# Turning cached pages on TensorE: sixteen float32 matmuls per pair of jobs against eight pass-through turns

## The chip, the cores and the metric

The kernel runs on one core of a Trainium2 chip. Five engines of that core work side by side and meet through semaphores: TensorE (PE, with its weight loads shown apart as PEld), VectorE (DVE), ScalarE (ACT), GpSimd (POOL) and SyncE (SP), which here issues nearly all transfers. TensorE writes into eight PSUM banks of 128 partitions x 512 float32; VectorE and ScalarE bring results from there to SBUF. The metric is the device time of one execution in microseconds; a change is told by the median of several runs.

## The reference

The program is one inference step of a decoder layer: a prompt of 1024 tokens and eight sequences of which each adds one token to 512 cached ones. One projection of 3344 columns feeds four head groups (FoX attention, NSA attention, pooling, memory attention), and their results go through a gate and an output projection. What matters here is the compression of the NSA group: blocks of 64 cached rows of 64 values are flattened to 4096 values, sent through a hidden layer of 256 with SiLU, and come back as one row of 64. It is done for keys (kind 0) and for values (kind 1), for two groups (g), for the 16 blocks of the prompt and the 8 x 8 blocks of the cached pages.

```python
def nsa_compress(rows, pe, w1, w2):
    B, L, G, dh = rows.shape
    nb = L // NSA_BLOCK
    blk = rows.reshape(B, nb, NSA_BLOCK, G, dh) + pe[:, None, :].astype(rows.dtype)
    flat = jnp.transpose(blk, (0, 1, 3, 2, 4)).reshape(B, nb, G, NSA_BLOCK * dh)
    hid = jax.nn.silu(jnp.einsum('bngf,fe->bnge', flat, w1))
    return jnp.einsum('bnge,ed->bngd', hid, w2)
```

```python
    nsa_past = c_nsa_kv[page_table].reshape(DB, past, 4, G_NSA, HEAD_DIM)
...
    k_cmp = nsa_compress(rows[:, :, 0], pe[0], w1[0], w2[0])
    v_cmp = nsa_compress(rows[:, :, 1], pe[1], w1[1], w2[1])
```

## The kernel before

The work on every engine follows one list, `STEPS`, written out by hand. Each entry is a step and a number; every engine walks the list in that order and issues its own part, and the engines wait for one another by semaphores alone. So the place of an entry sets what stands ahead of what in every queue.

The projection is cut into 31 tiles of 128 columns (`TILES`). Tile m is step `project` m, or three steps `chunk` 3m, 3m+1, 3m+2, each a third of the tokens (24 matmuls of 128x344: eight slices, three passes each, high and low halves of a float32 product, L658 to L660; the memory tiles, 3, 4, 6 and 7, have 24 of 128x256 in all). SyncE loads a tile's weights into `WR` (`load_w`, L2294), GpSimd splits them into `WH` and `WL` (L2151, L2153) once the tile two before is through, TensorE multiplies, and step `take` m brings the banks to SBUF, ScalarE the lower 64 partitions and VectorE the upper. `natural` m transposes a taken tile into token-major layout (L744 to L754).

The cached pages come in as sixteen jobs, `pair` 0 to 7 for the keys and 8 to 15 for the values, one per sequence and kind. SyncE loads a sequence's four pages as two slots (`load_pair`, L2298 and L2315): the 128 partitions of a slot are two pages x 64 pairs of rows, and its columns are the row of the pair r (0 or 1), the group g and the value. TensorE turns the slots into one bank (`pair_job`, L874), and one engine copies the bank into `FT`, the tile that the compression reads (part of the buffer `OB`): ScalarE for even jobs (in its helper `copy`, L1280), VectorE for odd ones (L1829). Even jobs own bank 6 and odd ones bank 7 together with the `natural` steps, so that the next job of a bank waits until the copy of the last is done (`job_a`, `job_d`). In `FT` a partition is r x 64 + value, and neighbouring row pairs lie 161 columns apart, so each copy writes with a stride. Before, each job made eight matmuls, each of a 128x64 piece of a slot against the float32 identity:

```python
for g in range(2):
    for r in range(2):
        last = mm(out[r * DH:(r + 1) * DH, (2 * g + a) * P:(2 * g + a + 1) * P],
                  pair_slot(q)[:, r, g * DH:(g + 1) * DH], ident[:, :], start=True, stop=True)
```

The trace shows two records for each of them.

`compress` 0 and 1 (L900) are 64 matmuls each, again two records for each; ScalarE then makes the SiLU (L1475) and signals `s_hs`. The first compression uses the banks of tile 16, which therefore waits for `s_hs`. `gather` is the copy of the prompt's own rows into `FT`.

Of the kernel before, what the change touches and what calls it, by code (L numbers as in the profile page):

```python
# [29 lines left out]
P = 128  # L30
# [115 lines left out]
def key_parts(nk):  # L146
# [19 lines left out]
         ("project", 16), ("pair", 10), ("pair", 11), ("natural", 15), ("take", 16),  # L166
         ("project", 17), ("pair", 12), ("pair", 13), ("pair", 14), ("pair", 15), ("take", 17),
# [68 lines left out]
def build(nc, x_p, x_s, c_fox, c_lf, c_nsa, st_win, st_pool, c_mem, ptab, mem_p, norm_g, w_in, b_f, pe_, w1,  # L236
# [3 lines left out]
    with ExitStack() as ctx:  # L240
# [23 lines left out]
        XT = sb("XT", [P, TT])  # L264
        NAT = sb("NAT", [P, NQ * 512])
        VW = sb("VW", [P, NQ * P])
# [138 lines left out]
        def pair_slot(q):  # L405


            if q < 12:
                where = NAT[:, 1024 + q * 256:1024 + (q + 1) * 256]
            elif q < 16:  # L410
                where = PP[:, (q - 8) * 256:(q - 7) * 256]
            elif 20 <= q < 28:
                where = NAT[:, (q - 20) * 512 + 256:(q - 19) * 512]
            else:
                where = VW[:, q % 4 * 256:(q % 4 + 1) * 256]
            return where.rearrange("p (r c) -> p r c", r=2)
# [19 lines left out]
        def ft_cols(n):  # L436

            return FT[:, :, R_PROMPT:R_ALL].rearrange("p j (g b n) -> p b g n j", g=2, b=NB)[:, n]

# [172 lines left out]
        def _(pe):  # L612
# [253 lines left out]
            def pair_job(n, kind):  # L866
# [3 lines left out]
                for a in range(2):  # L870
                    q = 16 * kind + 2 * n + a
                    for g in range(2):
                        for r in range(2):
                            last = mm(out[r * DH:(r + 1) * DH, (2 * g + a) * P:(2 * g + a + 1) * P],  # L874
                                      pair_slot(q)[:, r, g * DH:(g + 1) * DH], ident[:, :], start=True, stop=True)
# [309 lines left out]
            for step, n in STEPS:  # L1185
# [8 lines left out]
                elif step == "project":  # L1194
                    if n == 3:
                        pe.wait_ge(s_lo, 22)
                    if n in (16, 19):
                        pe.wait_ge(s_hs, 1 if n == 16 else 2)
                    project(n)
                elif step == "chunk":  # L1200
                    if n == 33:
                        pe.wait_ge(s_fD, mark["forget", 1][1])
                    if n == 60:
                        pe.wait_ge(s_fA, mark["natural", 18][0])
                        pe.wait_ge(s_fD, mark["compressed", 1][1])
# [53 lines left out]
        def _(act):  # L1259
# [174 lines left out]
            for step, n in STEPS:  # L1434
# [13 lines left out]
                elif step == "pair" and n % 2 == 0:  # L1448
# [3 lines left out]
                    done(copy(ft_cols(n % 8), out.rearrange("p (g n j) -> p g n j", g=2, n=8)))  # L1452
# [103 lines left out]
        def _(dve):  # L1556
# [248 lines left out]
            for step, n in STEPS:  # L1805
# [19 lines left out]
                elif step == "pair" and n % 2 == 1:  # L1825
# [3 lines left out]
                    done(v.tensor_copy(ft_cols(n % 8), out.rearrange("p (g n j) -> p g n j", g=2, n=8)))  # L1829
# [770 lines left out]
```

## Time and profile before

| what | value |
|---|---|
| median of 3 runs | 770.23 us (769.89 to 773.74) |
| the profiled execution | 772.12 us, span 770.4 us, mean granted clock 0.990 |
| TensorE busy | 726.8 us, 94% of the span |
| VectorE, ScalarE, GpSimd busy | 363.6, 273.6, 180.8 us |
| the job matmuls, L874 | 256 records, busy 15.9 us (9.8 + 3.9 + 2.2) |
| the job copies on VectorE, L1829 | 8, mean 1127 ns |

The span is the time from the first to the last instruction of one execution that the hardware profiler took; the time of that execution is 1.7 us more. A busy TensorE is not one at its peak. "Idle before" names what released an engine that had waited.

### The profile page before, as it was taken

The page shows a single profiled execution, that of the slowest core. Times are in us where ns is not written, and L with a number is a line of the kernel's source. Part 1 is how long each engine was busy: PE and PEld are TensorE (multiplying, and loading weights), DVE is VectorE, ACT ScalarE, POOL GpSimd, SP SyncE. Part 2 cuts the span into 40 slices and gives each one's busy share as a digit, 9 for nine tenths or more (in the row PEclk, how much of TensorE's full clock was granted, in tenths as well). Part 3 has the DMA queues.
Part 4 walks back from the last instruction along what each step waited for, and adds up shares of the span by engine and source line. Part 5 has one row for each costly group of instructions (what it writes and reads, how often), then busy time and mean ns, then how long its engine had stood idle before and what let it go on. Part 6 is the DMA issues. An engine that isn't in the chain of part 4 may idle for free.

```text
span 770.4 us, 15324 instructions
## 1 busy us (share of the span) xinstructions
PE 726.8 (94%) x5804; PEld 628.5 (82%) x5804; DVE 363.6 (47%) x738; ACT 273.6 (36%) x616; POOL 180.8 (23%) x186
## 2 busy tenths in 40 slices
PE   4999999998999999999999999999899999999995
PEld 2999967996778999899966776899788889877773
DVE  5742265415772301222557777469632237533344
ACT  7422355223673302211155677511122226211211
POOL 5046660143120420320231222325302220000000
PEclk9999999999999999999999999999999999999998
DMA  8414210352403556122410000022335687565521
GB/s 285 128 52 128 46 42 5 83 162 89 191 2 116 169 162 175 38 69 69 138 43 4 2 2 2 1 54 77 97 107 157 192 228 216 170 193 190 180 86 58
DMA packets 101737, 81.00 MB, mean 105 GB/s; under 512 B 9998, under 2 KB 95261, under 8 KB 101594
## 3 DMA queue, kind: packets, MB, share of 16 engines
q1 hardware_dynamic: 101664, 80.04, 34.6%
q8 instruction: 46, 0.75, 0.4%
q14 instruction: 25, 0.20, 0.1%
q10 hardware_dynamic: 2, 0.00, 0.0%
HBM read 70.39 MB, written 13.87 MB: 109 GB/s over the span
## 4 chain that ended last, share of the span: by engine, by line
PE 76%; SPq 7%; ACT 4%; issue 4%; DVE 4%; DMA 3%; POOL 2%; POOLq 0%; ACTq 0%; DVEq 0%
PE PS L658 16%; PE PS L660 15%; PE PS L659 15%; PE PS L835 6%; PE PS L789 5%; PE PS L900 5%; PE PS L811 4%; SPq L2315 2%; SPq L2298 2%; SPq L2456 2%; ACT PP L1382 1%; DVE PP L1671 1%; PE PS L1125 1%; DMA PP<-in_state_nsa_win 1%; PE PS L839 1%
## 5 line engine op out<-in xcount | busy, mean ns | idle before, releaser
L658 PE MATMUL PS<-HH,WH 128*128 128x344 f32 (+1 forms) x752 | 257.6, 343 | 3.5 <-DVE OB L1949 1.5
L660 PE MATMUL PS<-HH,WL 128*128 128x344 f32 (+1 forms) x752 | 252.5, 336 | 0.0
L659 PE MATMUL PS<-HL,WH 128*128 128x344 f32 (+1 forms) x752 | 252.2, 335 | 0.0
L658 PEld LDWEIGHTS PS<-HH,WH 128*128 128x128 f32 x752 | 143.5, 191 | 14.9 <-issue 4.2
L660 PEld LDWEIGHTS PS<-HH,WL 128*128 128x128 f32 x752 | 143.6, 191 | 5.8
L659 PEld LDWEIGHTS PS<-HL,WH 128*128 128x128 f32 x752 | 143.7, 191 | 5.5
L2151 POOL TENSOR_TENSOR WH<-WR,onesc 128x1024 fp32r<-128x1024 f32 x31 | 60.9, 1965 | 321.2 <-PE PS L660 198.8
L2153 POOL TENSOR_TENSOR WL<-WR,WH 128x1024 fp32r<-128x1024 f32 x31 | 76.7, 2473 | 2.4
L1392 ACT ACTIVATE PP<-PP,stat 128x640 f32<-128x640 f32 (+4 forms) x60 | 52.9, 887 | 13.5 <-DVE stat L1671 13.5
L1280 ACT ACTIVATE AUG<-PS 128x512 f32<-128x512 f32 (+3 forms) x73 | 43.1, 592 | 27.7 <-PE PS L811 27.6
L1726 DVE COPY AUG<-PS 128x512 f32<-128x512 f32 (+2 forms) x64 | 40.2, 643 | 25.1 <-PE PS L811 25.0
L811 PE MATMUL PS<-identr,PR 128*128 128x128 f32 x472 | 49.5, 250 | 2.7 <-DVE AUG L1726 1.2
L835 PEld LDWEIGHTS PS<-AUG,NAT 128*64 128x64 f32 x640 | 34.9, 136 | 18.2 <-issue 12.1
L835 PE MATMUL PS<-AUG,NAT 128*64 128x128 f32 (+1 forms) x640 | 45.9, 289 | 3.7 <-ACT AUG L1280 2.9
L789 PE MATMUL PS<-AUG 64*128 64x512 f32 (+2 forms) x216 | 44.2, 523 | 4.6 <-DVE stat L1671 2.5
L811 PEld LDWEIGHTS PS<-identr,PR 128*128 128x128 f32 x472 | 43.5, 140 | 4.2 <-DVE AUG L1726 1.9
L1280 ACT ACTIVATE NAT<-PS 128x512 f32<-128x512 f32 (+1 forms) x37 | 20.8, 563 | 61.1 <-PE PS L754 26.3
L1547 ACT ACTIVATE WR<-PP 128x1024 f32<-128x1024 f32 (+1 forms) x9 | 9.5, 1059 | 82.8 <-DVE PP L2116 75.6
L1987 DVE COPY NAT<-PS 128x512 f32<-128x512 f32 x16 | 11.1, 691 | 54.2 <-PE PS L1033 54.2
L1671 DVE CUSTOM_DVE_ANT_0 PP<-PS,OB 128x512 f32<-128x512 f32 (+7 forms) x48 | 29.6, 664 | 14.0 <-PE PS L789 13.1
L900 PE MATMUL PS<-OB,PP 128*128 128x161 f32 x256 | 35.5, 300 | 0.0
L900 PEld LDWEIGHTS PS<-OB,PP 128*128 128x128 f32 x256 | 35.2, 189 | 0.1
(373 smaller groups left out, 939.2 us busy)
## 6 DMA issues: line engine op xcount, KB each, us to landing
WR<-in_w_in SPq DMA_DIRECT2D x26, 512.0 KB, 4.8
PP<-in_nsa_w SPq DMA_DIRECT2D x16, 512.0 KB, 4.3
OB<-in_x_prompt SPq DMA_DIRECT2D x8, 512.0 KB, 4.9
out<-NAT SPq DMA_DIRECT2D x2, 2048.0 KB, 7.8
PP<-in_cache_fox_kv SPq DMA_DIRECT2D x32, 128.0 KB, 2.2
WR<-in_x_prompt SPq DMA_DIRECT2D x8, 512.0 KB, 4.2
out<-PP SPq DMA_DIRECT2D x8, 512.0 KB, 2.9
out<-in_state_nsa_win SPq DMA_DIRECT2D x1, 4088.0 KB
```

Source lines behind the costliest of these rows:

```text
L658: mm(out, lhs[0], rhs[0], start=(k == 0), stop=False)
L659: mm(out, lhs[0], rhs[1], start=False, stop=False)
L660: return mm(out, lhs[1], rhs[0], start=False, stop=(k == KC - 1))
L789: last = mm(bk(score_bank(u, e) + (skip + c) // 4)[:, at:at + n * P], q[r, i * P:(i + 1) * P], k[e][r, (k0 + c) * P:(k0 + c + n) * P], sta ...
L811: last = tr(bk(turn_bank(u, g))[:, (f - f0) * P:(f - f0 + 1) * P].bitcast(F32R), PPR[:, p0:p0 + P], identr[:, :])
L835: mm(bk(bank)[e * DH:(e + 1) * DH, c], v, p_, start=(b == 0), stop=(b == (1 if what == "mem" else nk - 1)))
L900: last = mm(bk(3 * kind + e)[:, 0:R_ALL + 1], w1s[:, n % 4, jj, e * P:(e + 1) * P], FT[:, j, :], start=(j == 0), stop=(j == NJ - 1))
L1280: return act1(out, in_, ACT.Copy)
L1392: last = act1(PP[:, c:c + nk * P], PP[:, c:c + nk * P], ACT.Exp, bias=stat[:, k:k + 1], scale=-1.0, accum_out=stat[:, 16 + k:17 + k])
L1726: v.tensor_copy(turned_p(u - 1, f, n), bk(turn_bank(u - 1, g))[:, 0:n * P]).then_inc(s_cD, 1)
L2151: g.tensor_tensor(hi_, WR[:, s, :, :], ones, ALU.mult).then_inc(s_wcp, 1)
L2153: g.tensor_tensor(lo_, WR[:, s, :, :], hi_.bitcast(F32), ALU.subtract).then_inc(s_split, 1)
```

## The change

Three things change. A job now turns each row pair member of a slot, all 128 columns of both groups at once, by one pass-through transpose against `identr` (four a job), so that the bank holds partitions g x 64 + value. Since `FT` wants r x 64 + value, the copy becomes four of 64x256, one for each r and g, two of which cross from one half of the partitions to the other. And in `STEPS`, tiles 16 and 17 go from `project` to three `chunk` steps, and the jobs stand between the thirds. `NATR`, `VWR` and `PPR` are the same bytes as `NAT`, `VW` and `PP` under the type that the pass-through takes.

```diff
-         ("project", 16), ("pair", 10), ("pair", 11), ("natural", 15), ("take", 16),
-         ("project", 17), ("pair", 12), ("pair", 13), ("pair", 14), ("pair", 15), ("take", 17),
+         ("chunk", 48), ("pair", 10), ("pair", 11), ("chunk", 49), ("chunk", 50), ("natural", 15), ("take", 16),
+         ("chunk", 51), ("pair", 12), ("pair", 13), ("chunk", 52), ("chunk", 53), ("pair", 14), ("pair", 15), ("take", 17),
...
+        def ft_part(n, r, g):
+
+            return ft_cols(n)[r * DH:(r + 1) * DH, g]
+
+        def turned_pair(out, r, g):
+
+            return out[g * DH:(g + 1) * DH, r * 256:(r + 1) * 256].rearrange("p (n j) -> p n j", n=8)
...
-                    for g in range(2):
-                        for r in range(2):
-                            last = mm(out[r * DH:(r + 1) * DH, (2 * g + a) * P:(2 * g + a + 1) * P],
-                                      pair_slot(q)[:, r, g * DH:(g + 1) * DH], ident[:, :], start=True, stop=True)
+                    for r in range(2):
+                        last = tr(out[:, (2 * r + a) * P:(2 * r + a + 1) * P].bitcast(F32R),
+                                  pair_slot(q, NATR, PPR, VWR)[:, r, :], identr[:, :])
...
-                    if n in (16, 19):
-                        pe.wait_ge(s_hs, 1 if n == 16 else 2)
+                    if n == 19:
+                        pe.wait_ge(s_hs, 2)
...
+                    if n == 48:
+                        pe.wait_ge(s_hs, 1)
...
-                    done(copy(ft_cols(n % 8), out.rearrange("p (g n j) -> p g n j", g=2, n=8)))
+                    for r in range(2):
+                        for h in range(2):
+                            last = copy(ft_part(n % 8, r, h), turned_pair(out, r, h))
+                    done(last)
...
-                    done(v.tensor_copy(ft_cols(n % 8), out.rearrange("p (g n j) -> p g n j", g=2, n=8)))
+                    for r in range(2):
+                        for h in range(2):
+                            last = v.tensor_copy(ft_part(n % 8, r, h), turned_pair(out, r, h))
+                    done(last)
```

On TensorE, around the end of tile 16, the order before was this: the last matmul of the tile, jobs 10 and 11 (each waits for its pages, `s_pair`, and for the copy that frees its bank, `s_fA` or `s_fD`), the transposes of tile 15 (L754), and the first matmul of tile 17.

```order
L660 MATMUL PS<-HH,WL 128x344
L874 MATMUL PS<-ident,NAT 64x128 [waits s_pair2,s_fA]
L874 MATMUL PS<-ident,NAT 64x128 x7
L874 MATMUL PS<-ident,NAT 64x128 [waits s_pair3,s_fD]
L874 MATMUL PS<-ident,NAT 64x128 x7
L754 MATMUL PS<-identr,XTR 128x128 [waits s_fA,s_evd,s_eva]
L754 MATMUL PS<-identr,XTR 128x128 x3
L754 MATMUL PS<-identr,XTR 128x128 [waits s_fD]
L754 MATMUL PS<-identr,XTR 128x128 x3
L658 MATMUL PS<-HH,WH 128x344 [waits s_evd,s_eva,s_split]
```

Now jobs 10 and 11 stand behind the first third of tile 16 (48 matmuls of it lie between the two pieces; all lines below are numbered some ten higher).

```order
L670 MATMUL PS<-HH,WL 128x344
L883 MATMUL PS<-identr,NATR 128x128 [waits s_pair2,s_fA]
L883 MATMUL PS<-identr,NATR 128x128 x3
L883 MATMUL PS<-identr,NATR 128x128 [waits s_pair3,s_fD]
L883 MATMUL PS<-identr,NATR 128x128 x3
L668 MATMUL PS<-HH,WH 128x344
...
L670 MATMUL PS<-HH,WL 128x344
L764 MATMUL PS<-identr,XTR 128x128 [waits s_fA,s_evd,s_eva]
L764 MATMUL PS<-identr,XTR 128x128 x3
L764 MATMUL PS<-identr,XTR 128x128 [waits s_fD]
L764 MATMUL PS<-identr,XTR 128x128 x3
L668 MATMUL PS<-HH,WH 128x344 [waits s_evd,s_eva,s_split]
```

The jobs are half as many instructions and have moved ahead of two thirds of the tile; the transposes of tile 15 no longer follow them directly. On TensorE at the end of tile 17, before, four jobs stood in one block ahead of tile 18:

```order
L660 MATMUL PS<-HH,WL 128x344
L874 MATMUL PS<-ident,NAT 64x128 [waits s_pair4,s_fA]
L874 MATMUL PS<-ident,NAT 64x128 x7
L874 MATMUL PS<-ident,NAT 64x128 [waits s_pair5,s_fD]
L874 MATMUL PS<-ident,NAT 64x128 x7
L874 MATMUL PS<-ident,VW 64x128 [waits s_pair6,s_fA]
L874 MATMUL PS<-ident,VW 64x128 x7
L874 MATMUL PS<-ident,VW 64x128 [waits s_pair7,s_fD]
L874 MATMUL PS<-ident,VW 64x128 x7
L658 MATMUL PS<-HH,WH 128x344 [waits s_evd,s_eva,s_split]
```

Now jobs 12 and 13 come behind the first third of tile 17, and 14 and 15 behind its end:

```order
L670 MATMUL PS<-HH,WL 128x344
L883 MATMUL PS<-identr,NATR 128x128 [waits s_pair4,s_fA]
L883 MATMUL PS<-identr,NATR 128x128 x3
L883 MATMUL PS<-identr,NATR 128x128 [waits s_pair5,s_fD]
L883 MATMUL PS<-identr,NATR 128x128 x3
L668 MATMUL PS<-HH,WH 128x344
...
L883 MATMUL PS<-identr,VWR 128x128 [waits s_pair6,s_fA]
L883 MATMUL PS<-identr,VWR 128x128 x3
L883 MATMUL PS<-identr,VWR 128x128 [waits s_pair7,s_fD]
L883 MATMUL PS<-identr,VWR 128x128 x3
L668 MATMUL PS<-HH,WH 128x344 [waits s_evd,s_eva,s_split]
```

Jobs 12 and 13 have moved forward past 48 matmuls. On ScalarE, behind the first compression, the queue before was the bias column (`peb`), the SiLU into `KW`, the copy of job 8, the gather, and the copy of job 10:

```order
L1280 ACTIVATE peb<-PS 128x1 x2
L1475 ACT_TABLE_LOAD
L1475 ACTIVATE KW<-PS,peb 128x160 x2
L1280 ACTIVATE OB<-PS 128x2x8x32
L1280 ACTIVATE OB<-XT 64x16x32 x2
L1280 ACTIVATE OB<-PS 128x2x8x32
```

Now:

```order
L1291 ACTIVATE peb<-PS 128x1 x2
L1489 ACT_TABLE_LOAD
L1489 ACTIVATE KW<-PS,peb 128x160 x2
L1291 ACTIVATE OB<-PS 64x8x32 x4
L1291 ACTIVATE OB<-XT 64x16x32 x2
L1291 ACTIVATE OB<-PS 64x8x32 x4
```

The order of ScalarE's work stays; each copy out of a job's bank is four. VectorE's odd jobs change in the same way.

## Rows read from the trace of the kernel before

**Rows 1.** The page's part 4: the chain that ended last, share by engine.

```profile
PE 76%; SPq 7%; ACT 4%; issue 4%; DVE 4%; DMA 3%; POOL 2%; POOLq 0%; ACTq 0%; DVEq 0%
```

**Rows 2.** Groups by line and shape: operation, count | busy us, mean ns | idle before.

```profile
L1280 ACT ACTIVATE OB<-XT 64x512 f32<-64x512 f32 x4 | 4.8, 1195 | 0.1
...
L1882 DVE COPY OB<-XT 64x512 f32<-64x512 f32 x4 | 2.7, 676 | 0.1
```

**Rows 3.** Timeline, 62 to 74 us, jobs 0 and 1: start, duration, engine, line.

```profile
64.03 1.12 ACT L1280 ACTIVATE OB<-PS 128x512 f32<-128x512 f32 x1 [10.94 <-PE PS L874]
...
64.90 1.16 DVE L1829 COPY OB<-PS 128x512 f32<-128x512 f32 x1 [1.68 <-PE PS L874]
66.09 0.17 DVE L1620 COPY QKN<-PS 64x8 f32<-64x8 f32 x1
66.18 1.23 DVE L1623 COPY AUG<-PS 64x1032 f32<-64x1032 f32 x1
...
73.06 0.36 ACT L1280 ACTIVATE XT<-PS 64x256 f32<-64x256 f32 x1
...
73.27 0.43 DVE L1613 COPY XT<-PS 64x256 f32<-64x256 f32 x1
```

**Rows 4.** The chain that ended last, in order of time: start, duration, what.

```profile
64.38 4.28 DMA WR<-in_w_in
...
70.79 2.40 POOL WL L2153
...
86.93 2.37 POOL WL L2153
...
91.58 2.37 POOL WL L2153
...
136.05 2.26 DMA PP<-in_cache_nsa_kv
138.45 1.09 PE PS L874 x16
...
160.16 0.62 PE PS L754 x8
...
173.46 1.02 PE PS L874 x16
```

**Rows 5.** Timeline of TensorE, jobs 8 to 15; idle before it and its releaser in brackets.

```profile
295.44 0.42 PE L658 MATMUL PS<-HH,WH 128*128 128x344 f32 x1 [0.56 <-ACT KW L1475]
...
306.97 1.97 PE L874 MATMUL PS<-ident,NAT 128*64 128x128 f32 x32
309.36 0.50 PE L754 MATMUL PS<-identr,XTR 128*128 128x128 f32 x4 [0.42 <-ACT OB L1280]
310.16 0.54 PE L754 MATMUL PS<-identr,XTR 128*128 128x128 f32 x4 [0.29 <-DVE OB L1829]
310.53 0.39 PE L658 MATMUL PS<-HH,WH 128*128 128x344 f32 x1
...
322.00 1.97 PE L874 MATMUL PS<-ident,NAT 128*64 128x128 f32 x32
324.30 1.97 PE L874 MATMUL PS<-ident,VW 128*64 128x128 f32 x32 [0.33 <-ACT OB L1280]
326.20 0.43 PE L658 MATMUL PS<-HH,WH 128*128 128x344 f32 x1
```

**Rows 6.** Timeline of ScalarE behind the first compression.

```profile
294.71 0.68 ACT L1475 ACTIVATE KW<-PS,peb 128x160 f32<-128x160 f32 x2
295.28 1.15 ACT L1280 ACTIVATE OB<-PS 128x512 f32<-128x512 f32 x1
```

**Rows 7.** Timeline of SyncE's queue: the issue of the last page loads.

```profile
299.15 11.18 SPq L2315 DMA_DIRECT2D VW<-in_cache_nsa_kv  x8
```

**Rows 8.** Stretches: busy us of each engine, granted clock, DMA share, GB/s.

```profile
573.40:576.80 3.40, 3.40 (x15) 3.40 (x14) 1.92 (x3) 0.00 (x0) 0.00 (x0) 0.52 0.63 183
569.20:572.70 3.50, 2.27 (x24) 1.84 (x21) 0.69 (x1) 1.75 (x3) 0.00 (x0) 1.00 0.59 167
```

More of the change, by code:

```diff
@@ L264, in build @@
         XT = sb("XT", [P, TT])
+        NATR = twin("NATR", [P, NQ * 512])
         NAT = sb("NAT", [P, NQ * 512])
+        VWR = twin("VWR", [P, NQ * P])
         VW = sb("VW", [P, NQ * P])
@@ L403, in build, with pair_slot @@
         g_row, one_row = OB[0:1, 7168:8192], OB[0:1, 8192:8192 + P]
-        def pair_slot(q):
+        def pair_slot(q, nat_=None, pp_=None, vw_=None):
+            nat_, pp_, vw_ = nat_ or NAT, pp_ or PP, vw_ or VW
             if q < 12:
-                where = NAT[:, 1024 + q * 256:1024 + (q + 1) * 256]
+                where = nat_[:, 1024 + q * 256:1024 + (q + 1) * 256]
             elif q < 16:
-                where = PP[:, (q - 8) * 256:(q - 7) * 256]
+                where = pp_[:, (q - 8) * 256:(q - 7) * 256]
             elif 20 <= q < 28:
-                where = NAT[:, (q - 20) * 512 + 256:(q - 19) * 512]
+                where = nat_[:, (q - 20) * 512 + 256:(q - 19) * 512]
             else:
-                where = VW[:, q % 4 * 256:(q % 4 + 1) * 256]
+                where = vw_[:, q % 4 * 256:(q % 4 + 1) * 256]
             return where.rearrange("p (r c) -> p r c", r=2)
```

## The prediction

> **What bounds the kernel now.** I read the chain that ended last first: TensorE (PE) is 76% of it [rows 1]. A microsecond of PE work saved is therefore a microsecond of time wherever PE itself is on the chain, and nothing where PE arrives early and waits for somebody else. So the question for each of the sixteen page jobs is who ends last just behind it. The jobs stand in three places. Jobs 0 to 5 lie between 62 and 95 us, where the chain leaves PE altogether: a weight tile lands at 64.38 + 4.28 = 68.66, GpSimd splits it until 70.79 + 2.40 = 73.19, and two later splits end at 89.30 and 93.95 [rows 4]. Jobs 6 and 7 are on the chain as PE work, at 138.45 (held until then by pages still landing, issued to landed 2.26) and 173.46 [rows 4]. Jobs 8 to 15 surround the first compression, and there PE waits four times: 0.56 for ScalarE's SiLU, 0.42 and 0.29 for the copies of jobs 10 and 11, 0.33 for the copy of job 12 [rows 5].
>
> **What the change does, part by part.**
>
> *The turns.* Two jobs were 32 PE records (sixteen float32 matmuls, two records each); from the start of one such block at 324.30 to the start of the next projection at 326.20 is 1.90 us [rows 5]. Now two jobs are eight pass-through turns of 128x128. The trace has that very shape in the natural-layout transposes: eight in 0.62 on the chain [rows 4]. So 1.90 becomes 0.62 to 0.64, and one job gives 0.63 of PE time: 16 x 0.63 = 10.1 if PE bounded all of them.
>
> *The copies.* One 128x512 copy with strided writes took 1.12 on ScalarE and 1.16 on VectorE [rows 3]. It becomes four of 64x256; call the price of one of these c. From below: an unstrided 64x256 copy out of a bank took 0.36 on ScalarE and 0.43 on VectorE [rows 3]. From above: a 64x512 copy into the same strided tile, but from SBUF, took 1.195 and 0.676 [rows 2], and half of the first plus a start-up gives about 0.7. I take 0.6 to 0.65: the nearest row is the old copy itself, with the same stride and source, and half of its columns should cost half of 1.12 and a start-up. A job then holds its engine 2.4 to 2.6 instead of 1.1. Whether that costs time is asked place by place.
>
> *Jobs 0 to 5: nothing.* PE saves 6 x 0.63 = 3.8 here and then waits for GpSimd: tile 5's projection can't start before 73.19, tile 7's not before 89.30, the gate tile's not before 93.95 [rows 4]. SyncE's issue of that weight load stands behind page loads that the change doesn't touch. Do the longer copies break that cover? The longest path is VectorE's: job 1's copy, which began at 64.90 and now begins 1.26 earlier, at 63.6 (4c), the eviction of tile 2 (0.17 and 1.23), job 3's copy (4c), tile 3's eviction (0.43), two transposes (0.3): 63.6 + 2.1 + 8c = 65.7 + 8c [rows 3]. With c = 0.65 that is 70.9, with 0.7 it is 71.3; the split ends at 73.19. It would take c = 0.93 to show. Cost 0, gain 0 (the bound upward is 3.8).
>
> *Jobs 6 and 7: the saving.* Job 6 starts when its pages have landed and is followed straight away by projection matmuls; 1.0 becomes 0.4. Job 7 the same. Together 1.26. Their longer copies have the rest of a 128x344 projection as cover.
>
> *Jobs 8 and 9: nothing.* They lie between the compression and tile 16. Tile 16 waits for the SiLU (two instructions of together 0.68, from 294.71, behind a table load), which starts from the end of the compression and not from the jobs: it began tile 16 at 295.44, when the jobs had already ended some 0.56 before [rows 5, 6]. The 1.26 saved becomes 1.26 more of that wait: 0.56 grows to 1.8.
>
> *Jobs 10 and 11: the saving and two waits.* Before, 306.97 to 310.53 = 3.56 held the two jobs, the wait for each of their copies and tile 15's transposes [rows 5]. Now the jobs stand after the first third of tile 16, and two thirds (72 matmuls take 306.97 - 295.44 = 11.53, so a third 3.84) lie between them and the transposes, against copies of 2.6 each. What is left is two blocks of eight turns, 1.26. Gain 2.30. The new wait is that of job 10 for job 8's copy, one third behind: ScalarE starts that copy at 295.28 [rows 6] and ends at 297.9 with c = 0.65; the third ends at 295.44 + 3.84 = 299.28. Cover of 1.4; it breaks at c = 1.0. Behind job 8's copy ScalarE's gather (2.4, two of 1.195) then runs until 300.3, which job 10's copy waits for and PE doesn't.
>
> *Jobs 12 to 15: the saving and one wait.* Before, 322.00 to 326.20 = 4.20 [rows 5]; now 2 x 0.63 = 1.26, with two thirds of tile 17 between the halves. Gain 2.94. The pages must have landed earlier than before: jobs 12 and 13 move forward by about 10. Their loads are issued before those of jobs 14 and 15, whose issue starts at 299.15 and lasts 11.18 [rows 7]; jobs 12 and 13 now come at about 312 and jobs 14 and 15 at about 320, so all are in.
>
> *Extra seams.* Two more switches between projection and turns: 0.05 to 0.1 each by the small overlap lost; I take 0.1 in all.
>
> *The sum* against the profiled execution: 1.26 + 0 + 2.30 + 2.94 - 0.1 = 6.4. That execution took 772.12 (span 770.4 and 1.7 around it), so 765.7; it is 1.9 above the median of the runs, 770.23, and for the median the forecast is **763.8 us**.
>
> **A rule that speaks against it.** The granted clock fell to 1.2 GHz three times: after 569.20 to 572.70, in which PE was busy for 2.27 of 3.50 us, mostly transposes and a wait, it was 0.52 in the next 3.40 us [rows 8]. Fifteen matmuls ran there; at 11.53 / 72 = 0.16 each they would need 2.4, so such a fall costs about 1.0, up to 1.6 when it lies wholly in projection work. The Trainium skill, "TensorE: Matmul & The Clock Gate" (Part 4, PE-mode transpose), says that transposes don't count as PE activity for the clock. By that rule the eight turns of jobs 8 and 9 and the 1.8 wait behind them are one idle stretch of 2.4 us, and job 6's wait and turns another; the sum by it would be 6.4 - 1.0 to 6.4 - 3.2, so 765 to 767. The trace agrees in so far as the fall above followed transposes; it shows none of it behind the float32 jobs.
>
> **The rivals.**
> 1. *The clock falls* at jobs 8 and 9 or at job 6. For it: the row at 569.20. Against it: there PE was weak for longer than the 2.4 us here, with the full-rate compression right ahead. One fall 764.9 to 765.4, two up to 767.
> 2. *Jobs 0 to 5 gain after all*, if the weight loads and splits follow PE more than I read: up to 3.8 more, 760.0. Against it: the chain names a DMA and GpSimd there.
> 3. *The saving is taken up* by a next wait in the late jobs (GpSimd's split of tile 18, an eviction queued behind four copies): if half of 5.2 goes, 766.5; if nearly all, 769. Against it: GpSimd has a whole projection for its split, and no row shows PE waiting for one there.
> 4. *Slower: the copies become the bound.* Place: VectorE at jobs 1 and 3, ScalarE at job 8. Loss 8(c - 0.93) + 4(c - 1.0); it eats 6.4 from c = 1.5 on, and is slower by over 0.5% from c = 1.8. That is more for 64x256 than the 1.16 that the whole 128x512 cost. With c = 1.1, the price of a full copy, the loss is 1.8 and the time 765.6.
>
> **How the numbers follow.** Less or more than 0.5% (3.9 us) is about what a measurement can tell from no change: the three runs shown lie 0.5% apart. My forecast (762 to 766) has 0.70, rival 1 has 0.11, rival 2 0.05, rival 3 0.10 (half of it within 0.5%), rival 4 in its mild form 0.02 and in its slow form 0.02. Faster takes the forecast, rivals 2 and most of 1, and part of 3: 0.83. Within 0.5% takes the rest of 1, half of 3: 0.14. Slower 0.03. The range holds the forecast with its unknown c and one fall of the clock, and reaches halfway to rivals 2 and 3: 761.0 to 767.4.
>
> **What would show it.** Two jobs of turns in 0.62 to 0.65; 64x256 copies of 0.6 to 0.7; PE still released by GpSimd at tile 5, with more than a microsecond of idle ahead of it; tile 16 released by the SiLU after about 1.8; no wait of PE for a copy at jobs 10 to 15; the stretch from tile 16's start to tile 18's start down from 30.8 (295.44 to 326.20) to 25.6. Wrong would be: PE waiting for a strided copy at 66 to 73 or at job 10, a low clock in 290 to 300, or a gain in front of the gate tile.

## The result and the profile after

The changed kernel took 767.37 us (median of 12 runs, 763.70 to 777.12) and the kernel before, run beside it, 772.11 (12 runs). The ratio is 0.9942, with a 95% interval of 0.9923 to 0.9962: 4.5 us faster, somewhere from 2.9 to 5.9. Three runs in a slower state (777.12 of the changed kernel, and 778.74 of e2 and 818.87 of e16 below) are left out of the ratios and of all means. The forecast was 763.8, a gain of 6.4 on the median of 770.23. The time lies just inside the upper end of the range (761.0 to 767.4), but the gain fell short: 4.5 against the runs beside it, 2.9 against that median.

The profiled execution of the changed kernel took 771.93 us (span 770.2, mean granted clock 0.981), almost the 772.12 of the one before (clock 0.990). A granted clock of 1.00 is 2.4 GHz here, one of 0.50 is 1.2 GHz. So one pair of traces has to be read for two things: what the steps did, and what the clock did.

**The steps.** The chain's shares are as before, with TensorE (PE) at 77% [rows 1]:

```profile
PE 77%; SPq 6%; ACT 4%; issue 4%; DVE 3%; DMA 3%; POOL 2%; POOLq 0%; DVEq 0%; ACTq 0%
```

The groups by line and shape give the new copies (count | busy us, mean ns | idle before):

```profile
L1291 ACT ACTIVATE OB<-PS 64x256 f32<-64x256 f32 x32 | 20.8, 650 | 22.1 <-PE PS L883 21.8
L1845 DVE COPY OB<-PS 64x256 f32<-64x256 f32 x32 | 20.5, 639 | 31.7 <-PE PS L883 31.3
```

One costs 0.65 on ScalarE and 0.64 on VectorE, so four hold an engine for 2.6 us where the single copy took 1.12 and 1.16 [rows 3]. The timeline of TensorE between 65 and 74 us (start, duration; idle before it and its releaser in brackets):

```profile
65.29 0.80 PE L883 MATMUL PS<-identr,NATR 128*128 128x128 f32 x8
66.50 0.36 PE L668 MATMUL PS<-MR,WH 128*128 128x256 f32 x1 [0.41 <-DVE AUG L1637]
69.38 0.30 PE L754 MATMUL PS<-identr,AUGR 128*128 128x128 f32 x2
72.31 0.52 PE L668 MATMUL PS<-HH,WH 128*128 128x344 f32 x1 [2.62 <-POOL WL L2170]
```

What the turns save here comes back as waiting: 2.62 for GpSimd's split ahead of tile 5, 0.41 for the eviction ahead of tile 4, and 0.87 ahead of tile 7. Tile 5 before:

```profile
73.23 0.42 PE L658 MATMUL PS<-HH,WH 128*128 128x344 f32 x1 [0.32 <-POOL WL L2153]
```

The late jobs, against [rows 5]:

```profile
293.50 0.90 PE L883 MATMUL PS<-identr,VWR 128*128 128x128 f32 x8
296.23 0.43 PE L668 MATMUL PS<-HH,WH 128*128 128x344 f32 x1 [1.83 <-ACT KW L1489]
...
301.65 0.79 PE L883 MATMUL PS<-identr,NATR 128*128 128x128 f32 x8
...
309.91 0.81 PE L764 MATMUL PS<-identr,XTR 128*128 128x128 f32 x8
...
314.39 0.80 PE L883 MATMUL PS<-identr,NATR 128*128 128x128 f32 x8
...
322.65 0.80 PE L883 MATMUL PS<-identr,VWR 128*128 128x128 f32 x8
323.29 0.39 PE L668 MATMUL PS<-HH,WH 128*128 128x344 f32 x1
```

No bracket names a copy any more: the three waits for L1280 and L1829 are gone. Eight turns take 0.64 from their start to the next projection (322.65 to 323.29). The wait for the SiLU is 1.83, as forecast.

**The clock.** One number in these rows is wrong for the plan: chunk 48 begins at 296.23 and the turns behind it at 301.65, 5.42 for 24 matmuls that should need 3.84. The view by stretches (busy us and count for PE, its weight loads, VectorE, ScalarE, GpSimd, then granted clock, DMA share, GB/s) shows why, in three places of the changed kernel:

```profile
72.50:75.90 3.40, 3.40 (x13) 3.40 (x13) 0.00 (x0) 0.00 (x0) 3.21 (x2) 0.50 0.52 154
140.80:144.20 3.40, 3.40 (x14) 3.40 (x13) 2.86 (x11) 2.65 (x5) 0.00 (x0) 0.51 0.21 57
297.80:301.20 3.40, 3.40 (x14) 3.40 (x13) 0.70 (x2) 3.13 (x4) 0.00 (x0) 0.50 1.01 339
```

The kernel before had the upper level throughout these three stretches:

```profile
72.50:75.90 3.40, 3.08 (x22) 2.94 (x21) 0.72 (x2) 0.54 (x2) 2.97 (x3) 1.00 0.41 109
140.80:144.20 3.40, 3.40 (x24) 3.40 (x23) 3.06 (x12) 1.19 (x3) 0.00 (x0) 1.00 0.30 50
297.80:301.20 3.40, 3.40 (x23) 3.40 (x22) 0.00 (x0) 0.78 (x1) 0.00 (x0) 1.00 1.07 364
```

In the changed kernel the granted clock is at 1.2 GHz behind the 2.62 wait at tile 5, behind job 6's wait for its pages (1.21), and behind the turns of jobs 8 and 9 with the 1.83 wait; 13 or 14 matmuls run in 3.40 us, where 24 to 27 run in such a stretch at the upper level (next fence). A second execution of the same kernel, profiled later (e8 below), has the same waits, 2.57 and 1.82, but of the three falls only that at tile 5:

```profile
72.30:75.70 3.40, 3.40 (x13) 3.40 (x13) 0.00 (x0) 0.00 (x0) 3.29 (x2) 0.50 0.52 154
140.80:144.20 3.40, 3.40 (x24) 3.40 (x23) 3.06 (x12) 3.34 (x6) 0.00 (x0) 1.00 0.28 59
297.80:301.20 3.40, 3.40 (x27) 3.38 (x26) 1.01 (x3) 3.34 (x4) 0.00 (x0) 1.00 1.09 370
```

There chunk 48 took 3.88 up to the next turns:

```profile
295.73 0.42 PE L668 MATMUL PS<-HH,WH 128*128 128x344 f32 x1 [1.82 <-ACT KW L1489]
...
299.61 0.80 PE L883 MATMUL PS<-identr,NATR 128*128 128x128 f32 x8
...
321.25 0.39 PE L668 MATMUL PS<-HH,WH 128*128 128x344 f32 x1
```

So one fall costs 5.42 - 3.88 = 1.54, and without it tile 16's start to tile 18's start is 321.25 - 295.73 = 25.52, against 30.8 before and 25.6 forecast.

### The profile page after: what moved, and what is told of

The parts are those of the page before. It is cut to its first block, busy times and chain, and to the rows that moved or that the text cites. A ratio compares the mean times of both kernels' runs of the same rounds, so it can differ in the third digit from the quotient of the medians.

```text
span 770.2 us, 14988 instructions
## 1 busy us (share of the span) xinstructions
PE 721.2 (94%) x5612; PEld 625.4 (81%) x5612; DVE 374.7 (49%) x762; ACT 286.2 (37%) x640; POOL 180.6 (23%) x186
## 4 chain that ended last, share of the span: by engine, by line
PE 77%; SPq 6%; ACT 4%; issue 4%; DVE 3%; DMA 3%; POOL 2%; POOLq 0%; DVEq 0%; ACTq 0%
PE PS L668 16%; PE PS L670 15%; PE PS L669 15%; PE PS L845 6%; PE PS L799 5%; PE PS L909 5%; PE PS L821 4%; SPq L2473 3%; ACT PP L1393 1%; DVE PP L1685 1%; PE PS L1134 1%; DMA PP<-in_state_nsa_win 1%; POOL WL L2170 1%; PE PS L849 1%; SPq L2315 1%
## 5 line engine op out<-in xcount | busy, mean ns | idle before, releaser
L668 PEld LDWEIGHTS PS<-HH,WH 128*128 128x128 f32 x752 | 145.4, 193 | 17.9 <-issue 3.7
L670 PEld LDWEIGHTS PS<-HH,WL 128*128 128x128 f32 x752 | 145.5, 193 | 5.8
L669 PEld LDWEIGHTS PS<-HL,WH 128*128 128x128 f32 x752 | 145.5, 193 | 5.5
L1291 ACT ACTIVATE OB<-PS 64x256 f32<-64x256 f32 (+2 forms) x39 | 24.7, 633 | 36.7 <-PE PS L883 21.8
L1845 DVE COPY OB<-PS 64x256 f32<-64x256 f32 x32 | 20.5, 639 | 31.7 <-PE PS L883 31.3
```

What stands on the lines that cost most here:

```text
L668: mm(out, lhs[0], rhs[0], start=(k == 0), stop=False)
L669: mm(out, lhs[0], rhs[1], start=False, stop=False)
L670: return mm(out, lhs[1], rhs[0], start=False, stop=(k == KC - 1))
L1291: return act1(out, in_, ACT.Copy)
```

## The experiments

My theory going in (the waiting theory): the steps do what the sum says; but where TensorE is faster ahead of a wait that does not move, it now idles there behind turns, and the granted clock falls to 1.2 GHz, 1.5 us each time. Rivals: the turns themselves bring the clock down (turn theory); falls come anywhere and a term of the sum was too large (scatter theory); the four copies hold something up (copy theory); the order of the steps is to blame (order theory).

Every run lists its time and its mean granted clock, so each kernel has two numbers besides its time. **Time times clock** is about what a run would take at the upper level throughout, if TensorE were the bound throughout; **lost** is time less that product. "At full clock" below means by the product. The kernel is not bound by TensorE throughout: in all 20 profiles the clock is low in the last 2.4 to 5.8 us too, when TensorE has nothing left to do, so 1.2 to 2.9 us of every kernel's "lost" cost no time. Only differences between kernels count. Means over the runs, with their standard error:

| kernel | runs | time | mean clock | time x clock | lost | ratio to before, 95% |
|---|---|---|---|---|---|---|
| before, beside the experiments | 95 | 771.1 ±0.2 | 0.9921 | 765.1 ±0.1 | 6.1 ±0.2 | |
| changed (first and e8) | 23 | 768.1 ±0.5 | 0.9867 | 757.9 ±0.2 | 10.2 ±0.5 | 0.9942; e8 0.9964 [0.9937, 0.9992] |
| e1 turns in 7, 10 to 15 | 12 | 767.7 ±0.7 | 0.9882 | 758.6 ±0.3 | 9.1 ±0.7 | 0.9958 [0.9936, 0.9981] |
| e2 turns in 0 to 6, 8, 9 | 11 | 772.7 ±1.0 | 0.9863 | 762.1 ±0.4 | 10.6 ±0.8 | 1.0038 [1.0013, 1.0063] |
| e3, e11 waits filled, matmuls | 15 | 765.8 ±0.6 | 0.9887 | 757.1 ±0.3 | 8.7 ±0.7 | 0.9916, 0.9927 [0.9904, 0.9951] |
| e4, e12 waits filled, turns | 13 | 765.4 ±0.5 | 0.9885 | 756.6 ±0.3 | 8.8 ±0.7 | 0.9927, 0.9917 [0.9886, 0.9948] |
| e5 order alone | 12 | 771.8 ±0.4 | 0.9898 | 763.9 ±0.4 | 7.9 ±0.4 | 1.0000 [0.9981, 1.0020] |
| e6 turns alone | 12 | 774.9 ±0.7 | 0.9850 | 763.3 ±0.3 | 11.6 ±0.8 | 1.0036 [1.0011, 1.0061] |
| e7 two moves, turns 6 to 15 | 6 | 761.6 ±0.4 | 0.9920 | 755.5 ±0.2 | 6.1 ±0.3 | 0.9864 [0.9838, 0.9891] |
| e9, e17 two moves, all turns | 11 | 763.8 ±0.5 | 0.9899 | 756.1 ±0.5 | 7.7 ±0.9 | 0.9913, 0.9897 [0.9877, 0.9916] |
| e10 two moves, no turns | 12 | 768.3 ±0.4 | 0.9921 | 762.3 ±0.4 | 6.1 ±0.3 | 0.9964 [0.9942, 0.9986] |
| e13 as e9, early waits filled, matmuls | 4 | 761.9 ±0.6 | 0.9917 | 755.6 ±0.7 | 6.3 ±1.0 | 0.9876 [0.9853, 0.9899] |
| e14, e18 the same, turns | 11 | 761.9 ±0.8 | 0.9908 | 754.9 ±0.3 | 7.0 ±0.7 | 0.9869, 0.9880 [0.9847, 0.9914] |
| e15 third first alone | 6 | 762.8 ±0.9 | 0.9908 | 755.8 ±0.3 | 7.0 ±0.8 | 0.9892 [0.9866, 0.9918] |
| e16 job 6 moved alone | 5 | 764.7 ±1.1 | 0.9916 | 758.3 ±0.4 | 6.4 ±1.1 | 0.9924 [0.9895, 0.9953] |

Where two kernels share a row, both ratios stand and the interval is that of the second. The product is repeatable: the changed kernel's two batches, measured apart, gave 757.9 and 758.0, and the five batches of before 764.7 to 765.7.

**e8, the changed kernel once more.** No edit.

> The changed kernel unaltered, beside the others on one chip. If the shortfall is of the clock: time times mean clock 6 to 7 below before (the sum of the prediction was 6.4), mean clock 0.004 to 0.006 below before's. If a term of the sum was too large: the same mean clock as before and time times clock only 4 to 5 below. The profile tells too whether the falls of its first profile (tile 5, after job 6, chunk 48) come in each execution or only in some.

Time times clock 758.0 where before's runs in that batch had 764.9: 6.9 lower. Mean clock 0.986 against 0.992. The shortfall is the clock's, and of the scatter theory the part with "a term of the sum was too large" is out. The falls do not come in every execution, as the second set of stretches above shows.

**e1 and e2, each half of the turns.** `TURNED` lists the jobs that keep turns and four copies; the others have their float32 matmuls and single copy back, on all engines.

```diff
+TURNED = (7, 10, 11, 12, 13, 14, 15)      # e2: (0, 1, 2, 3, 4, 5, 6, 8, 9)
...
-                    for r in range(2):
-                        last = tr(...)
+                    if 8 * kind + n in TURNED:
+                        for r in range(2):
+                            last = tr(...)
+                        continue
+                    for g in range(2):
+                        for r in range(2):
+                            last = mm(...)
```

> Turns and four copies only in jobs 7 and 10 to 15; jobs 0 to 6, 8 and 9 are eight float32 matmuls and one copy again; the order of after stays. Waiting theory (time freed ahead of a wait that does not move leaves TensorE idle, and the granted clock then falls for 3.4 us, 1.5 us lost each time): the falls at tile 5, after job 6 and at chunk 48 go, the gains of job 7 (0.63), jobs 10 and 11 (2.30) and jobs 12 to 15 (2.94) stay less 0.1: about 5.8 below before, some 766.3 where before stands at 772.1, and the clock of before. Turn theory (the turns themselves, not the wait behind them, let the clock fall): falls now near jobs 10 to 15, where turns stand alone, no better than the changed kernel. Scatter theory (falls come anywhere whatever is done, a term of the sum was too large): the changed kernel's gain less job 6, 4.1, some 768.

> The complement: turns and four copies in jobs 0 to 6, 8 and 9 alone, float32 matmuls and one copy in jobs 7 and 10 to 15, order of after. Waiting theory: job 6 gives 0.63 and the order 1.0, and the falls at tile 5, job 6 and chunk 48 come, one to three of them in a run at 1.5 each: between 0 and 3 slower than before, 772 to 775 where before stands at 772.1. Scatter theory: 1.6 faster, 770.5. Copy theory (the four copies hold up what follows): waits on ACT or DVE in front of tiles 4 to 9, which the profile would name.

At full clock e1 came out 6.5 below before (5.8 expected) and e2 3.0 below (1.6 expected; where its other 1.4 come from I did not follow up). e1's profile has no fall at tile 5 or chunk 48, as the waiting theory wants, and none at jobs 10 to 15, where the turn theory wanted them. But its mean clock was no better than 0.9882: its profile shows a fall at job 6 with float32 matmuls there again, and two together at 188 us, in the attention phase, some 12 us behind job 7's turns. So the half of the waiting theory's forecast that is about the clock did not come for e1: it lost 3.0 ±0.8 more than before, though it frees no time ahead of tile 5 or chunk 48. e2 is slower than before, 3.0 gained at full clock and 4.5 ±0.9 more lost to the clock, as expected of the half that mostly shortens work ahead of waits. TensorE waited for no strided copy in front of tiles 4 to 9; the copy theory has only the 0.48 ahead of tile 4 in e2's profile, for an eviction that stands behind such copies.

**e3, e11 and e4, e12, something to do in the waits.** Instructions whose result nobody reads, into a bank that the next third begins afresh; the wait for the split comes behind them.

```diff
+FILL = {5: 14, 7: 5, "job": 6, 16: 10}    # e4: {5: 28, 7: 10, "job": 14, 16: 20}
...
+            def filler(out, count):
+                for _ in range(count):
+                    mm(out[:, 0:CH], hh[:, 0, 0:P], hh[:, 0, 0:CH], start=True, stop=True)
+                    # e4: tr(out[:, 0:P].bitcast(F32R), identr[:, :], identr[:, :])
...
-                pe.wait_ge(s_split, m + 1)
                 if m >= 2:
                     pe.wait_ge(s_eva, m - 1)
                     pe.wait_ge(s_evd, DVE_TAKES[m - 1])
+                if m in FILL:
+                    filler(bk(3 * s), FILL[m])
+                pe.wait_ge(s_split, m + 1)
```

> The changed kernel with matmuls of no use in the waits: 14 ahead of tile 5's wait, 5 ahead of tile 7's, 6 ahead of job 6's, 10 ahead of chunk 48's, each of 128x344 into a bank that the next third starts afresh (about 0.16 us each, so 2.3, 0.8, 1.0 and 1.6 of the waits of 2.62, 0.87, 1.21 and 1.83). Waiting and turn theories: no fall at the three places, tile 5's 72 matmuls take 11.6 and chunk 48 takes 4.0, and the sum of the prediction is reached, 6.4 below before: 765.7 where before stands at 772.1. Scatter theory: the changed kernel's time, 767.4, with as many falls.

> The kernel with matmuls in the waits a second time, for more executions: time times mean clock 757 to 758, as the changed kernel; mean clock 0.990 as in its first 6 runs, 764.5. If that was chance: 0.987 and 767.5.

> The same places filled with pass-through turns of 128x128 (28, 10, 14 and 20 of them, about 0.08 us each), so TensorE is as busy as with the matmuls but with turns. Waiting theory, if any instruction keeps the clock: no fall at the three places, 765.7 where before stands at 772.1. Turn theory (turns do not hold the clock): the falls at tile 5 (13.1 instead of 11.6 for 72 matmuls), after job 6 and at chunk 48 (5.6 instead of 4.0) stay or grow, 767.4 or more.

> The kernel with pass-through turns in the waits a second time: if turns hold the clock as matmuls do, its mean clock is that of the kernel with matmuls in the same batch; if turns do not, it is that of the changed kernel, 0.986 to 0.988, and the time 1 to 2 us above the one with matmuls.

In none of the four profiles does the clock fall at tile 5 or at chunk 48. In that of e12 the 28 turns ahead of tile 5 run from 70.35, and the two stretches behind them have the upper level:

```profile
70.35 2.58 PE L676 MATMUL PS<-identr 128*128 128x128 f32 x28
```

and by stretches, clock third from the end:

```profile
72.50:75.90 3.40, 3.40 (x25) 3.40 (x25) 0.00 (x0) 0.00 (x0) 3.32 (x2) 1.00 0.52 154
75.90:79.30 3.40, 3.40 (x24) 3.40 (x23) 0.00 (x0) 0.00 (x0) 0.95 (x1) 1.00 0.27 12
```

But at tile 5 this says little, for what was filled was not the long wait of the changed kernel. In e12's profile TensorE had done its last work ahead of the turns at 70.18 + 0.30, and the split was through at 69.72 + 2.40 = 72.12:

```profile
70.18 0.34 PE L762 MATMUL PS<-identr,AUGR 128*128 128x128 f32 x2
69.72 2.40 POOL L2182 TENSOR_TENSOR WL<-WR,WH 128x1024 fp32r<-128x1024 f32 x1
```

So an idle TensorE would have waited some 1.7 us there, and 0.9 to 1.3 in the profiles of e3, e4 and e11. Behind waits as short as that the clock did not fall when they were left empty either (table below). At chunk 48 it is otherwise: the wait was 1.82 or 1.83 in each of the five profiles in which it stood empty behind turns.

Between matmuls and turns the runs show no difference (8.7 and 8.8 lost, ±0.7 each), which speaks against the turn theory. Against the changed kernel's 10.2 only 1.5 ±0.7 was won back, not the 4 that the waiting theory in its first form promised. e3's first six runs at 0.990 were partly chance; the repeat, e11, stood at 0.988. At job 6, three of the four profiles still fall.

**e5 and e6, the order alone and the turns alone.**

```diff
# e5: pair_job and both engines' copies as before, the steps as changed
# e6: turns and copies as changed, the steps as before:
-         ("chunk", 48), ("pair", 10), ("pair", 11), ("chunk", 49), ("chunk", 50), ("natural", 15), ("take", 16),
-         ("chunk", 51), ("pair", 12), ("pair", 13), ("chunk", 52), ("chunk", 53), ("pair", 14), ("pair", 15), ("take", 17),
+         ("project", 16), ("pair", 10), ("pair", 11), ("natural", 15), ("take", 16),
+         ("project", 17), ("pair", 12), ("pair", 13), ("pair", 14), ("pair", 15), ("take", 17),
```

> The float32 matmuls and single copies of before in all jobs, with the changed order alone (jobs 10 to 15 between thirds of tiles 16 and 17). The sum gives the waits of 0.42, 0.29 and 0.33 back: 1.0 faster, 769.6 where before stands at 770.7. If the turns are what brings the extra clock falls, time times mean clock is 1.0 below before's 764.7 and the mean clock stays at before's 0.992; if it is the order that brings them, the mean clock goes to 0.987 or so, as with the changed kernel, and the time is 773.

> Turns and four copies in all 16 jobs, with the order of before (tiles 16 and 17 whole, jobs 10 and 11 and 12 to 15 behind them). Jobs 14 and 15 and natural 15 now stand behind the 2.6 of the copies of 12, 13 and 10, 11: waits of about 1.9 and 1.6 in place of 0.29 to 0.42, so of the 3.0 that the faster turns of jobs 10 to 15 give, most is lost: time times mean clock some 3 us above the changed kernel's 757.9, at 760 to 761. Turn theory: mean clock 0.987 as with the changed kernel, or lower for the new waits, 771 to 772. Order theory: mean clock 0.992, 767.

e5: 1.2 below before at full clock (1.0 expected), and 1.8 ±0.4 more lost, so no faster. Why the order alone loses more I could not tell: its one profile has a fall at job 6, where its code is that of before. e6: 763.3 at full clock, 5.4 above the changed kernel; I had expected some 3. The waits for the copies are longer than I had worked out (1.9 and 1.6), and the kernel is slower than before:

```profile
314.29 0.85 PE L764 MATMUL PS<-identr,XTR 128*128 128x128 f32 x8 [2.37 <-ACT OB L1291]
...
329.45 0.87 PE L883 MATMUL PS<-identr,VWR 128*128 128x128 f32 x8 [2.28 <-ACT OB L1291]
```

It also lost the most to the clock, 11.6. Behind the second of these two new waits the clock fell in its profile, behind the first it did not (by stretches):

```profile
314.90:318.30 3.40, 3.40 (x24) 3.40 (x24) 2.10 (x3) 1.51 (x3) 0.90 (x1) 1.00 0.38 91
330.30:333.70 3.40, 3.40 (x14) 3.40 (x14) 3.26 (x6) 3.34 (x6) 0.72 (x1) 0.50 0.46 119
```

The turns need the new order far more than the float32 matmuls do: it is worth 1.2 without them and 5.4 with them.

**e7, e9, e10, e15, e16: taking the two late waits away.** Two moves. Tile 16 begins with its last third, whose bank the SiLU does not read; and job 6 stands behind chunk 29, where its pages have landed.

```diff
-         ("chunk", 28), ("gates", 0), ("pair", 6), ("chunk", 29), ("take", 9),
-         ("chunk", 30),
+         ("chunk", 28), ("gates", 0), ("chunk", 29), ("take", 9),
+         ("pair", 6), ("chunk", 30),
...
-         ("chunk", 48), ("pair", 10), ("pair", 11), ("chunk", 49), ("chunk", 50), ("natural", 15),
+         ("chunk", 50), ("chunk", 48), ("pair", 10), ("pair", 11), ("chunk", 49), ("natural", 15),
...
-                if c == 0 and ks[0] == 0:
+                if c == (2 if m == 16 else 0) and ks[0] == 0:
...
-                if c == 2:
+                if c == (1 if m == 16 else 2):
                     last.then_inc(s_proj, 1)
```

e7 has turns in jobs 6 to 15 (`TURNED = tuple(range(6, 16))`), e9 and its repeat e17 in all, e10 in none; e15 and e16 are e7 with one move each.

> A try at more: turns and four copies in jobs 6 to 15, float32 in 0 to 5; tile 16 begins with its last third (bank 2, which the SiLU does not read), so that 4 us of matmuls stand where TensorE waited 1.83 for the SiLU; job 6 moved behind chunk 29, past its wait of 1.21 for the DMA. By the sum 1.83 and 1.21 less than the changed kernel: time times mean clock 754.8 where the changed kernel has 757.9. Waiting theory: also fewer clock falls than the changed kernel (0.990), 762.5. If falls come whatever waits there are: 0.987, 764.5. If a later wait takes the time up (the eviction of tile 15 or the split of tile 17): 757.9 and 767.

> The order of the kernel with tile 16's last third first, and turns in all 16 jobs, 0 to 5 too. By the steps jobs 0 to 5 give nothing, so time times mean clock is that of the kernel with float32 there, 755.5. Waiting theory: the wait of 2.6 at tile 5 is back behind turns, and the fall there comes in a good part of the executions: mean clock lower by 0.001 to 0.003, 762.5 to 764. If the first jobs' turns have no part in the clock: 0.992 and 761.6.

> The kernel with turns in all 16 jobs and tile 16's last third first a second time, beside the same with its two early waits filled, on one chip. If the early waits bring the clock down: mean clock 0.988 and 764.6 as in its first 6 runs, 3 us above the filled one. If that was chance: 762, within 1 us of the filled one.

> That order with float32 matmuls and single copies in all 16 jobs: what the moves of tile 16's third and of job 6 are worth without the turns. By the sum 1.0 for the changed order, 0.56 for the wait at tile 16, 1.16 for that of job 6: time times mean clock 2.7 below before's 764.8, 762.1. If the two moves take falls away (waiting theory), the mean clock is at before's 0.992 or above, where the changed order alone had 0.990: 768 to 769. If the moves do nothing to the clock: 0.990 and 770.

> Turns in jobs 6 to 15 and tile 16's last third first, but job 6 back in front of chunk 29 with its wait of 1.2 for the DMA. Time times mean clock 1.2 above the 755.5 of the kernel with both moves: 756.7. If this wait brings falls: mean clock 0.990 and 764.3; if not, 0.992 and 762.8.

> Turns in jobs 6 to 15 and job 6 behind chunk 29, but tile 16 in its own order with the wait of 1.83 for the SiLU. Time times mean clock 1.8 above the 755.5 of the kernel with both moves: 757.3. If this wait brings falls: mean clock 0.990 and 765; if not, 0.992 and 763.4.

e7 is the fastest without filler and beats both kernels: 761.7 (median), ratio 0.9864. Behind the turns of jobs 8 and 9 the projection now follows at once, with no bracket, and 0.74 after the turns began:

```profile
289.64 0.90 PE L885 MATMUL PS<-identr,VWR 128*128 128x128 f32 x8
290.38 0.39 PE L669 MATMUL PS<-HH,WH 128*128 128x344 f32 x1
```

e10 against e7 is the cleanest test of the turn theory: ten jobs turned, the moves the same, and the clock's loss is 6.1 ±0.3 in both, while the time drops by 6.7 (e10 itself came as expected, 762.1 and 768 to 769). e16 keeps the 1.82 wait behind the turns of jobs 8 and 9, and its profile falls there once more:

```profile
292.84 0.42 PE L669 MATMUL PS<-HH,WH 128*128 128x344 f32 x1 [1.82 <-ACT KW L1499]
```

and in the view by stretches:

```profile
294.00:297.40 3.40, 3.40 (x14) 3.40 (x13) 1.11 (x2) 3.35 (x4) 0.00 (x0) 0.51 0.90 300
```

At full clock the third is worth 2.8 ±0.4 (e16 to e7; 1.8 expected) and job 6's move 0.3 (e15 to e7; 1.2 expected). The clock's loss in e15 and e16, 7.0 and 6.4, is not to be told from e7's 6.1 with so few runs. e9 first looked as though the early turns cost 3 us of clock (764.6 against 761.6); its repeat e17 stood at 762.9, so that was in good part chance.

**e13, e14, e18: all turns, the early waits filled.** e9 with the filler of e3 or e4 at tiles 5 and 7.

> Turns in all 16 jobs with the order that begins tile 16 with its last third, and matmuls of no use in the two waits that the turns of jobs 0 to 5 leave, 14 ahead of tile 5 and 5 ahead of tile 7. If these two waits are why the kernel without the matmuls stood at a mean clock of 0.988 and 764.6, this one is back at 0.992 and 761.6, with time times mean clock 755.5 as both. If the clock was lower there by chance or for the turns themselves: 0.988 and 764.5.

> The same with pass-through turns in the two waits, 28 and 10. If a busy TensorE holds the clock whatever it does: 0.992 and 761.6, as with matmuls. If turns do not hold it: 0.988 and 764.5.

> The same kernel with 28 turns in tile 5's wait and 10 in tile 7's a second time: mean clock 0.992, time times mean clock 754 to 755.5, 760 to 761.6, if the waits are what counts and turns hold the clock; otherwise as the unfilled one beside it.

e13 and e14 gave 761.9 and 760.6, as if the filling won back 3 to 4 us. Side by side in one batch, e17 without and e18 with it had the same mean, 762.9, where 760 to 761.6 had been expected of e18. What filling the early waits is worth on the clock stays between 0 and 2 us (7.7 ±0.9 lost without, 6.8 ±0.6 over the 15 runs of e13, e14 and e18 with).

Of these three profiles, e18's alone had a long wait at tile 5, some 3.0 us; the 28 turns stood in it, and 0.56 of it stayed empty:

```profile
71.64 2.58 PE L677 MATMUL PS<-identr 128*128 128x128 f32 x28
74.79 0.43 PE L670 MATMUL PS<-HH,WH 128*128 128x344 f32 x1 [0.56 <-POOL WL L2191]
```

The stretch behind it has the upper level:

```profile
74.80:78.20 3.40, 3.40 (x21) 3.40 (x22) 0.00 (x0) 0.00 (x0) 3.03 (x2) 1.00 0.53 154
```

**Place by place.** The times say how much is lost, not where. For that I went through all 20 profiles (one of each kernel) and noted, for each place, the wait that TensorE had there and whether the granted clock fell right behind it:

| place | what stood there | profiles | fell |
|---|---|---|---|
| tile 5 | turns, then a wait of 2.57 to 2.82 (changed, e6, e8) | 3 | 3 |
| | a wait of up to 1.84 (before, e1, e2, e5, e7, e9, e10, e15, e16, e17) | 10 | 0 |
| | a wait of some 0.9 to 1.8, filled (e3, e4, e11 to e14) | 6 | 0 |
| | a wait of some 3.0, filled with turns but for 0.56 (e18) | 1 | 0 |
| chunk 48 | turns of jobs 8, 9, then a wait of 1.82 or 1.83 (changed, e2, e6, e8, e16) | 5 | 3 |
| | float32 jobs and a wait of 0.56 (before, e1, e5) | 3 | 0 |
| | the wait filled (e3, e4, e11, e12) | 4 | 0 |
| | tile 16's last third first (e7, e9, e10, e13 to e15, e17, e18) | 8 | 0 |
| job 6 | in its old place, waiting 1.16 to 1.33 for its pages | 8 | 5 |
| | in its old place, the wait filled | 4 | 3 |
| | moved behind chunk 29 (the fall then right behind the gate matmuls) | 8 | 2 |

At tile 5 and chunk 48 this is what the waiting theory says, though at tile 5 only e18 tells what a filler does in a long wait. There the turns of the jobs do not stand right ahead of the wait: 24 projection matmuls lie between (66.50 to 69.38 in the changed kernel). The wait at tile 5 isn't the same in each execution, since it hangs on when the weight tile lands: even the kernels with turns in jobs 0 to 3 had 0.80 and 0.90 (e2, e9) beside 1.84 (e17) and 2.82 (e6). At job 6 it is another matter: there the clock falls behind float32 jobs too (e1, e5), and with the wait filled. It stands behind 2.1 us of gate matmuls with 16 columns, and the kernel before may have that fall in some executions; its one profile has not. And there is a fourth place, which no run tested: a fall between 182 and 191 us, in the attention phase, is in 9 of the 16 profiles whose job 7 (at some 175 us) is turned, and in none of the 4 with float32 there (before, e2, e5, e10). These are too few to tell; e7 against e10 speaks against a cost of it.

## Why the prediction was wrong

- *The turns and the copies*: right. Eight turns 0.64 (0.62 to 0.64 forecast), a copy 0.65 and 0.64 (0.6 to 0.65), and in the changed kernel no wait of TensorE for one; the 0.41 ahead of tile 4 is for an eviction that VectorE does behind job 1's four copies.
- *Jobs 0 to 5, and 8 and 9, in time*: right. The gain came back as waits of 2.62, 0.41 and 0.87, and of 1.83 (1.8 forecast). At full clock e7 with float32 in jobs 0 to 5 and e9 with turns there are the same (755.5 ±0.2 and 756.1 ±0.5).
- *Jobs 6, 7 and 10 to 15*: right. In e8 the stretch from tile 16 to tile 18 took 25.52 (25.6).
- *The sum*: 7.2 ±0.2 at full clock (765.1 - 757.9) against 6.4. The 0.8 above it is traced to no place. Rivals 2, 3 and 4 are out as explanations of the small gain: nothing was taken up later and no copy was the bound.
- **The step that failed** is the price of nothing put on the time freed ahead of the waits that stay: "Cost 0, gain 0" for jobs 0 to 5, "The 1.26 saved becomes 1.26 more of that wait" for 8 and 9. More broadly, the sum has no term for the clock, and the clock took 4.1 ±0.5 us (10.2 - 6.1 lost). That leaves 7.2 - 4.1 = 3.1 in the mean over all runs, and 4.5 in the first comparison. That the clock falls behind the lengthened waits is shown at tile 5 and chunk 48 (3 of 3 and 3 of 5 profiles, against none where the wait was short or gone); that all of the 4.1 belongs to them is not (see the last point). This was rival 1, with 1.54 a fall inside the 1.0 to 1.6 that I gave it; I gave it 0.11. I had set it aside by one row: TensorE at 569.20 to 572.70 was weak for longer than 2.4 us [rows 8]. One fall in one execution is no bound, and a single profile of before could not show a place that falls only in some executions. And I looked at jobs 8 and 9 and at job 6 alone: tile 5, whose wait I had named as the cover that makes the early jobs free, is where it fell in both profiles of the changed kernel. The low clock in 290 to 300 that I had named as a sign of being wrong was there in the first profile.
- *Luck*: the time is inside the range only because the range allowed for one fall and because the steps gave 0.8 more than the sum, for no reason that I had.
- *The rule weighed in the prediction.* The Trainium skill, "TensorE: Matmul & The Clock Gate" (Part 4, PE-mode transpose), says of a transpose that "it doesn't count as PE-busy the same way". What I worked out by it, 765 to 767, is close to the time, but the runs speak against its ground here: pass-through turns as filler left the clock as matmuls did (8.8 ±0.7 and 8.7 ±0.7 lost), there is no fall at chunk 48 in the two profiles with turns in the wait (e4, e12) nor at tile 5 in e18's, and ten turned jobs with no wait behind them (e7 against e10) cost no clock. Three profiles are few, so this is not settled.
- *What stays open.* The falls at tile 5 and chunk 48, 3 in the two profiles of the changed kernel, come to 2.3 us an execution of the 4.1; the rest (job 6, the place behind job 7, and falls in the attention and sample phases that come and go in every kernel) isn't settled to a place. Filling the waits won back 1.5 ±0.7; e1, which lengthens neither of the two waits, still lost 3.0 ±0.8 more than before, and the order alone 1.8 ±0.4 more. Why is open. So is what each of the two late waits contributes.

## What to carry to other kernels

Time saved on TensorE ahead of a wait that does not move is not free: it lengthens the idle stretch, and the clock may fall behind it, at 1.5 us a time here. So before speeding up work that sits in front of a wait, put other real work into that wait (the third of a tile whose bank is free brought 2.8 us at full clock here). And where a gain of 1% is at stake, compare time times mean clock beside the time: here it told the work's gain from the clock's loss to some 0.3 us, where six runs of time alone misled me twice.

## What I had not expected of the hardware

- The same instructions with the same waits (1.83 and 1.82 at chunk 48, 1.21 and 1.19 at job 6) were followed by a clock of 0.50 in one execution and 1.00 in the next.
- Back-to-back turns of 128x128 that nobody reads stood in a wait of some 3.0 us at tile 5 in one profile (28 of them, 2.58 us, in e18), and the granted clock stayed at 1.00; behind waits of 2.57 to 2.82 that were left empty it fell in three profiles of three.
